# Key scores of a query head placed behind the first half block of the next head, and low halves for the expert product taken inside the second head's selection

**Profiler page.** The page is one execution under the profiler, slowest core; times in us unless marked ns, Lnnn a source line. Parts: engine busy times, 40 slices in busy tenths (PEclk is TensorE's granted clock), DMA queues, the critical chain, the costliest instruction groups (busy, mean ns, idle before and its releaser), DMA issues.

```text
span 1985.0 us, 38174 instructions
## 1 busy us (share of the span) xinstructions
PE 1944.1 (98%) x13914; PEld 1903.4 (96%) x13914; DVE 1373.4 (69%) x2489; ACT 786.0 (40%) x1327; POOL 1038.8 (52%) x807
## 2 busy tenths in 40 slices
PE   7999999999999999999999999999999999999998
PEld 6999998998998999999999999999999999999998
DVE  7555556545499699899997821132358999999997
ACT  5434435334333533443434433344333333333333
POOL 1122123424323777477677677600078888888860
PEclk8999999999999999999999999999999999999998
DMA  6443622221454243344433343655479999999992
GB/s 249 160 156 126 198 93 94 86 85 54 134 177 136 94 139 131 130 134 138 134 130 130 135 138 133 215 193 184 148 270 357 383 385 388 391 383 387 389 395 107
DMA packets 186967, 391.30 MB, mean 197 GB/s; under 512 B 31601, under 2 KB 100881, under 8 KB 186769
## 3 DMA queue, kind: packets, MB, share of 16 engines
q1 hardware_dynamic: 146064, 306.22, 44.0%
q0 software_dynamic: 40832, 84.26, 11.6%
HBM read 322.25 MB, written 68.09 MB: 197 GB/s over the span
## 4 chain that ended last, share of the span: by engine, by line
PE 94%; DVE 3%; ACT 1%; issue 1%; POOL 0%; DMA 0%; SPq 0%; DVEq 0%; ACTq 0%
PE bank L965 28%; PE bank L967 28%; PE bank L966 28%; PE bank L1012 2%; PE bank L1388 1%; PE bank L1021 1%; PE bank L1275 1%; PE bank L1303 1%; DVE sq_sum L1959 1%; PE bank L1035 1%; PE bank L1066 1%; DVE h_lo L1969 0%; POOL h_lo L810 0%; DMA xT<-in_x 0%; DVE memn L2027 0%
## 5 line engine op out<-in xcount | busy, mean ns | idle before, releaser
L965 PE MATMUL bank<-h_hi,u_hi 128*128 128x272 f32 x3056 | 889.3, 291 | 10.8 <-DVE u_lo L1976 2.6
L967 PE MATMUL bank<-h_hi,u_lo 128*128 128x272 f32 x3056 | 885.4, 290 | 0.0
L966 PE MATMUL bank<-h_lo,u_hi 128*128 128x272 f32 x3056 | 880.2, 288 | 0.0
L965 PEld LDWEIGHTS bank<-h_hi,u_hi 128*128 128x128 f32 x3056 | 576.8, 189 | 17.6 <-issue 7.9
L966 PEld LDWEIGHTS bank<-h_lo,u_hi 128*128 128x128 f32 x3056 | 577.2, 189 | 0.5
L967 PEld LDWEIGHTS bank<-h_hi,u_lo 128*128 128x128 f32 x3056 | 575.8, 188 | 0.0
L870 POOL DMA_INDIRECT scratch_gates<-total,gidx x384 | 439.5, 1144 | 165.3 <-issue 115.0
L1815 ACT ACTIVATE u_hi<-wring 128x1024 fp32r<-128x1024 f32 x271 | 286.6, 1058 | 345.6 <-PE bank L967 288.8
L2275 DVE TENSOR_TENSOR u_lo<-wring,u_hi 128x1024 fp32r<-128x1024 f32 x252 | 307.7, 1222 | 155.1 <-ACT u_hi L1815 152.2
L801 POOL TENSOR_TENSOR u_lo<-wring,u_hi 128x1024 fp32r<-128x1024 f32 x65 | 159.7, 2458 | 420.5 <-ACT u_hi L1515 285.6
L965 PE MATMUL bank<-w_hi,u_hi 128*128 128x384 f32 x1016 | 339.4, 334 | 0.0
(11 more groups left out here) (322 smaller groups left out, 1896.7 us busy)
## 6 DMA issues: line engine op xcount, KB each, us to landing
wring<-in_u SPq DMA_DIRECT2D x128, 512.0 KB, 3.4
wring<-in_v SPq DMA_DIRECT2D x128, 512.0 KB, 10.3
scratch_act<-actb SPq DMA_DIRECT2D x128, 272.0 KB, 2.1
scratch_gates<-zeros SPq DMA_DIRECT2D x64, 384.0 KB, 4.5
g<-scratch_gates SPq DMA_DIRECT2D x32, 768.0 KB, 4.8
a<-scratch_act SPq DMA_DIRECT2D x31, 768.0 KB
wring<-in_w_in SPq DMA_DIRECT2D x28, 512.0 KB, 4.3
wring<-in_w_x SPq DMA_DIRECT2D x24, 512.0 KB, 5.0
```

What stands on the lines that cost most here:

```text
L965: pe.matmul(out, whi, xhi, start=first, stop=False)
L966: pe.matmul(out, whi, xlo, start=False, stop=False)
L967: return pe.matmul(out, wlo, xhi, start=False, stop=last)
```

**Starting point.**

| what | value |
|---|---|
| median of three runs | 1986.29 us (1986.2 to 1988.26) |
| the profiled execution's own time | 1986.78 us |
| its span in the profile | 1985.0 us |
| TensorE busy | 1944.1 us (98%) |
| VectorE busy | 1373.4 us (69%) |
| ScalarE busy | 786.0 us (40%) |
| GpSimd busy | 1038.8 us (52%) |
| share of the chain that ended last, by engine | TensorE 94%, VectorE 3%, ScalarE 1%, issue 1% |
| key scores of one head (20 matmul records) | 2.89 us |
| first and last key score record start at | 541.5 and 657.1 us |

**Reference program.**

```python
def peer(h, w_pq, pk1, pk2, u_tab, v_tab):
    ...
        q = (hb @ w_pq).astype(jnp.float32).reshape(PEER_BLOCK, PEER_HEADS, 2, D_KEY // 2)
        s1 = jnp.einsum('tpd,pnd->tpn', q[:, :, 0], pk1.astype(jnp.float32))
        s2 = jnp.einsum('tpd,pnd->tpn', q[:, :, 1], pk2.astype(jnp.float32))
        v1, i1 = lax.top_k(s1, PEER_TOPK)
        v2, i2 = lax.top_k(s2, PEER_TOPK)
        cand = (v1[..., :, None] + v2[..., None, :]).reshape(PEER_BLOCK, PEER_HEADS, PEER_TOPK * PEER_TOPK)
        ...
        sc, pos = lax.top_k(cand, PEER_TOPK)
        e = jnp.take_along_axis(cidx, pos, axis=-1)
        gate = jax.nn.softmax(sc, axis=-1)
        u = jnp.take(u_tab, e, axis=0).astype(jnp.float32)
        act = jax.nn.gelu(jnp.einsum('tpkd,td->tpk', u, hb.astype(jnp.float32)), approximate=False)
        vv = jnp.take(v_tab, e, axis=0).astype(jnp.float32)
        return jnp.einsum('tpk,tpkd->td', gate * act, vv).astype(h.dtype)
```

**Patch.** The key scores of a head no longer follow its second block at once. They come after the first half product of the following head, and those of the eighth head after the first tile of the expert product. ScalarE copies them out right after it has drained that half product (for the eighth head, ahead of the first gelu). The exponential of the first head's gates moves from before the last pair of heads to a place inside it. VectorE subtracts the low halves of `hx` at step 16 of the second head's 19 selection steps instead of after the last. The bulk queue asks for the first gates one tile later.

```diff
@@ -105,6 +105,7 @@
 EXP_AFTER = (0, 1, 6, 12, 18)
 EARLY = 2
 LOW_EVERY = 4.6
+HALVES_AT = 16
 ZEROS = 64
 ZROW = ND * KEYS * KEYS // (ZEROS * P)
 ZW = ZROW // 4
@@ -738,7 +739,7 @@
 
             for j in range(GROUP):
                 first_tile(W0 - 1, j, d["u"], W0, False)
-                if j == 1:
+                if j == 2:
                     for t in range(NTD):
                         sp.wait_ge(scattered[t], 16 * PH * TOPK)
                     load_gates(W0)
@@ -1359,6 +1360,18 @@
                     m = product(out, slot, c, h, c == 0, c == C - 1)
                 m.then_inc(unit_done, 1)
 
+            def key_scores(j, landed, queries, free):
+
+                pe.wait_ge(pk_landed[j], landed)
+                pe.wait_ge(unit_taken, queries)
+                pe.wait_ge(sc_taken, free)
+                for s in range(2):
+                    for t in range(NT):
+                        rows = TILES[t][1]
+                        o = bank[4 + s][:, t * P:(t + 1) * P] if t < 4 else bank[6][0:rows, s * P:(s + 1) * P]
+                        m = pe.matmul(o, qpT[:, s, tile_cols(t)], pk[:, j, s], start=True, stop=True)
+                m.then_inc(sc_ready, 1)
+
             def two_heads(i, first, last):
                 for j in range(2):
                     for s in range(2):
@@ -1378,15 +1391,11 @@
                         else:
                             for h in range(2):
                                 unit(n, 2 * j + s, h, s)
-                    pe.wait_ge(pk_landed[j], i * 16 + 16)
-                    pe.wait_ge(unit_taken, i * 8 + (4 * j + 4 + 4))
-                    pe.wait_ge(sc_taken, i * 2 + (j + 1))
-                    for s in range(2):
-                        for t in range(NT):
-                            rows = TILES[t][1]
-                            o = bank[4 + s][:, t * P:(t + 1) * P] if t < 4 else bank[6][0:rows, s * P:(s + 1) * P]
-                            m = pe.matmul(o, qpT[:, s, tile_cols(t)], pk[:, j, s], start=True, stop=True)
-                    m.then_inc(sc_ready, 1)
+                                if s == 0 and h == 0:
+                                    if j:
+                                        key_scores(0, i * 16 + 16, i * 8 + 8, i * 2 + 1)
+                                    else:
+                                        key_scores(1, i * 16, i * 8 + 4, i * 2)
 
             two_heads(0, True, False)
             with pe.Fori(0, PH // 2 - 2) as i:
@@ -1407,9 +1416,10 @@
                     for h in range(2):
                         unit(g * GROUP + (NPQ + j), j, h, j)
 
-            pe.wait_ge(sc_taken, 1 + PH)
             for j in range(GROUP):
                 first_products(0, j, True)
+                if j == 0:
+                    key_scores(1, 8 * PH, 4 * PH + 4, PH)
             with pe.Fori(0, KEYS // GROUP - U1_GROUPS) as i:
                 for j in range(GROUP):
                     first_products(i + U1_GROUPS, j, False)
@@ -1820,6 +1830,18 @@
                 mine = gexp[:, slice(*EXP_HEADS[unit])].rearrange("p h t k -> p (h t k)")
                 act.activation(mine, mine, ACT.Exp).then_inc(gexp_ready, 1)
 
+            def scores_out(p, first):
+
+                if first:
+                    act.wait_ge(rcol_ready, 2)
+                mine = sc[:, bass.ds(p, 1)].rearrange("p h s t n -> p (h s) t n")
+                for t in range(NT - 1):
+                    for s in range(2):
+                        act.activation(mine[:, s, t], bank[4 + s][:, t * P:(t + 1) * P], ACT.Copy,
+                                       scale=rcol[:, t:t + 1])
+                act.activation(mine[0:TS, :, 4], bank[6][0:TS, 0:2 * P].rearrange("p (s n) -> p s n", s=2),
+                               ACT.Copy, scale=rcol[0:TS, NT - 1:NT]).then_inc(sc_taken, 1)
+
             def two_heads(i, first, last):
                 for j in range(2):
                     for s in range(2):
@@ -1830,10 +1852,17 @@
                             for c in range(C - 1):
                                 act.wait_ge(chunk_free, c + 1)
                                 act.activation(hs[0][:, c], hx[c], ACT.Copy).then_inc(xh_ready, 1)
+                        if last and b == 1:
+                            gate_exp(0)
                         for h in range(2):
                             act.wait_ge(unit_done, i * 8 + (4 + 2 * b + h + 1))
+                            earlier = s == 0 and h == 0 and not (first and j == 0)
+                            if earlier:
+                                act.wait_ge(sc_ready, i * 2 + j)
                             act.activation(qpT[:, s, half(h)], bank[(2 * b + h + 2) % 4][:, 0:HT],
                                            ACT.Copy).then_inc(unit_taken, 1)
+                            if earlier:
+                                scores_out(i * 2 + (j - 1) if j else i * 2 - 1, first and j == 1)
                         if first and b == 0:
                             roots(NORM_FFN)
                             for rows, t in ((slice(0, P), slice(0, NT - 1)), (slice(0, TS), slice(NT - 1, NT))):
@@ -1842,21 +1871,10 @@
                             a.then_inc(rcol_ready, 1)
                         if last and b == 3:
                             act.activation(hs[0][:, C - 1], hx[C - 1], ACT.Copy).then_inc(xh_ready, 1)
-                    act.wait_ge(sc_ready, i * 2 + (j + 1))
-                    if first and j == 0:
-                        act.wait_ge(rcol_ready, 2)
-                    mine = sc[:, bass.ds(i * 2 + j, 1)].rearrange("p h s t n -> p (h s) t n")
-                    for t in range(NT - 1):
-                        for s in range(2):
-                            act.activation(mine[:, s, t], bank[4 + s][:, t * P:(t + 1) * P], ACT.Copy,
-                                           scale=rcol[:, t:t + 1])
-                    act.activation(mine[0:TS, :, 4], bank[6][0:TS, 0:2 * P].rearrange("p (s n) -> p s n", s=2),
-                                   ACT.Copy, scale=rcol[0:TS, NT - 1:NT]).then_inc(sc_taken, 1)
 
             two_heads(0, True, False)
             with act.Fori(0, PH // 2 - 2) as i:
                 two_heads(i + 1, False, False)
-            gate_exp(0)
             two_heads(PH // 2 - 1, False, True)
 
 
@@ -1868,6 +1886,8 @@
 
             for n in range(1, RING - 1):
                 high(4 + 2 * NPQ, n, 16 * (PQ_TURN[n] + NPQ // 4), us[0][n])
+            act.wait_ge(sc_ready, PH)
+            scores_out(PH - 1, False)
 
             def gelu(g, j):
 
@@ -2369,12 +2389,13 @@
                     if waiting is not None and (n == 3 * NT - 1 if waiting == 0 else lows >= GROUP * EXP_AFTER[waiting] + 2):
                         finished(waiting)
                         waiting = None
-                if p == 1:
-                    for c in range(C):
-                        dve.wait_ge(xh_ready, HALVES_FIRST + c + 1)
-                        dve.tensor_tensor(hs[1][:, c], hx[c], hs[0][:, c].bitcast(F32), ALU.subtract).then_inc(xl_ready, 1)
-                    dve.wait_ge(xl_ready, HALVES_FIRST + C)
-                    no_squares()
+                    if p == 1 and n == HALVES_AT:
+                        for c in range(C):
+                            dve.wait_ge(xh_ready, HALVES_FIRST + c + 1)
+                            dve.tensor_tensor(hs[1][:, c], hx[c], hs[0][:, c].bitcast(F32),
+                                              ALU.subtract).then_inc(xl_ready, 1)
+                        dve.wait_ge(xl_ready, HALVES_FIRST + C)
+                        no_squares()
                 if p + 1 == EXP_HEADS[unit][1]:
                     assert waiting is None and lows <= GROUP * EXP_AFTER[unit] + 4
                     dve.sem_inc(dif_ready, 1)
```

**Outcome.** The edit hardly moved the run time (-0.39%).

The changed kernel takes 1979.39 us in the median of seven runs (1978.28 to 1980.27), against 1986.35 us for seven runs of the kernel before (1986.05 to 1988.26). The ratio is 0.9961, with a 95% interval of 0.9952 to 0.9971. The profiled execution took 1978.57 us, with a span of 1976.8 us.

The account below looks back on a forecast made before the run. TensorE was taken to bound 541 to 660 us; 8.6 us of waits less 0.8, 0.4 and 1.0 gives 6.4 us, passed on to the end: 1979.7 us predicted, between 1977.0 and 1983.0.

Parts of the forecast that it names:

- The waits that go: TensorE, 541 to 660 us: its pauses at the key scores, expert product and one weight block, together 8.6 us, would go.
- drains ahead of eight score blocks: Before each head's key scores TensorE waits for ScalarE to drain the last half product: 4.5 us over eight heads, removed.
- the eighth head's copies: Before the expert product TensorE waits 2.6 us for the eighth head's scores to be copied out; removed.
- behind the exponential: TensorE waits once 1.5 us for a rounded weight block behind the first gate exponential; moving the exponential behind it removes this.
- Entering and leaving the scores: On TensorE, entering and leaving each head's key scores should still cost about 0.1 us, 0.8 us in all.
- under 0.5 us of waiting: Wait expected on VectorE's low halves once step 16 gives 7 us back; 0.4 us in the sum.
- the old place of the low halves: Low halves after VectorE's whole selection would be late by several microseconds, with the last query block some 5.5 us earlier.
- The gelu of the first expert tile: Eighth head's copies and table loads precede this gelu; the third tile needs that bank: a new wait of about 1 us.

**Why the prediction was right, and where a step of it was wrong.**

The forecast was 1979.7 us, the measurement 1979.39 us. The mechanism was right in the main; that the sum met the time so closely was partly luck, because its errors cancelled.

**Main cause.** The kernel is faster because TensorE no longer stands still around the key scores. With the first seven heads' scores put back behind their own head, the kernel took 1983.29 us instead of 1979.39, and with the eighth head's alone put back ahead of the expert product 1982.65 us. In the stretch from the second query block to the end of the profiled executions that is 4.6 and 3.7 us, where the change as a whole took 9.4 us from it.

**The waits that go.** The forecast removed 8.6 us: 4.5 for drains ahead of eight score blocks, 2.6 for the eighth head's copies, 1.5 behind the exponential. All of them went. But the term was too small. Counted from matmul start to matmul start, each entry had cost 0.7 us and not 0.56, which makes 5.7 us; four late query blocks had cost 1.2 us; the scores themselves 0.7 us; the block behind the exponential 1.7 us; and behind the 2.6 us wait TensorE had run its next 15 steps at the half clock (granted clock 0.54), another 1.5 us. Together 13.4 us were removed.

**Entering and leaving the scores.** The forecast took 0.8 us off the gain for it, at an estimated 0.1 us a head. That was wrong: the 0.1 us on leaving the scores was in the kernel before as well, and the entry is now no longer than any other step, 0.12 us.

**VectorE.** The forecast was under 0.5 us of waiting; it was 0.60. Right in kind. It also said that the old place of the low halves would be late by several microseconds, since 7 us of selection stand ahead of them. With only that place undone, VectorE ended the low halves 2.7 us later, counted from the start of the stretch, and the stretch took 2.8 us longer. So this held in kind as well. It was not the whole 7 us, as the eight subtractions take 10.2 us when started early, two of them held up by GpSimd, and 7.4 when started late. The wait for the low halves grew by only 0.66 us, because TensorE itself came 2.1 us late in that execution.

**The gelu of the first expert tile.** The forecast was 1 us of waiting for a bank behind copies and table loads; 0.51 us was measured, 0.75 us by the steps. The place was right, the size too large. ScalarE's timeline in the kernel after has the second load that the forecast rested on, and the gelu right behind it:

```profile
663.42 1.28 ACT L1898 ACT_TABLE_LOAD   x1
664.72 0.69 ACT L1898 ACTIVATE actb<-bank 128x272 f32<-128x272 f32 x2
```

**What was not foreseen.** TensorE waits 2.05 us ahead of the last query block. GpSimd makes the low half of that block's weights only after two gate scatters, and these wait 7.7 us for the first head's gates from VectorE. VectorE has those gates 100.2 us behind the second query block's start, against 100.7 before the change, so the sooner TensorE arrives, the longer it waits there. The forecast had it there 5.5 us earlier; it came 8.5 us earlier and started the block 6.4 us earlier. That path was missing from the forecast, at a price of 2.3 us with the slower step behind the wait. With these scatters moved behind the low half the wait was gone and the kernel took 1975.38 us.

**The exponential.** The forecast valued its move at the 1.5 us wait behind it. With the exponential alone put back, that wait did not return, since the weight block no longer stands behind the copies; yet the kernel took 1983.38 us. In the profiled execution GpSimd's low halves then fell on two additions of VectorE's selection and delayed the first gates by some 2.3 us, and the wait ahead of the last query block grew from 2.05 to 5.0 us. The move pays, but here not by the mechanism of the forecast.

Removed 13.4 us instead of 8.6, new waits of 3.9 us instead of 1.4, and no charge of 0.8: the net is 9.5 us instead of 6.4 for the changed stretch. The one profiled span fell by 8.2 us, since the unchanged part ahead took 1.2 us longer in that execution, and the medians fell by 7.0 us.

**What to carry to other kernels.**

Put independent work behind the last product of a group, so that its drain runs under that work, and price the gap from start to start of the bounding engine's instructions rather than by the listed wait. When a change lets one engine arrive earlier, go through every queue that feeds it for an item that waits on another engine's unchanged pace; here two scatters in GpSimd's program held up a product that they had nothing to do with. Changes of this kind don't add up part by part, so undo one part at a time before valuing it.

**What the runs showed of the hardware that was not expected.**

**The half clock after a short wait.** TensorE's granted clock fell to about half for 3.1 to 3.6 us behind waits of 2.56 us (0.54 in the kernel before; 0.51 with the eighth head's scores put back) and 2.63 us (0.51, with the low halves put back), and for 5.6 us behind one of 5.0 us (0.50, with the exponential put back). In the kernel with the eighth head's scores put back another wait of 2.63 us left it at 1.00, and so did the new kernel's 2.05 us. So a wait of this size cost its own length or up to 1.5 us more, and its length alone did not tell which.

**Some VectorE instructions wait for GpSimd's subtraction to end.** A subtraction of GpSimd takes 2.4 us here. In the kernel after, a subtraction of GpSimd lasted from 651.05 to 653.47 us, and two of VectorE's that need 0.71 us each took 3.56 us together. Other two-input instructions and scaled copies were stretched too, such as a copy of 32 x 256 elements from 0.27 to 2.47 us. The Trainium skill, GPSIMD Engine Reference, section Specifications, says that GpSimd shares its SBUF interfaces with VectorE, with contention for VectorE instructions "in a 2-port perf mode or with two SBUF inputs". The Trainium skill, SBUF — State Buffer, section "SBUF: two separate sides", calls it an exclusive lock for the whole instruction. The traces agree: in the case above, VectorE's held-up instruction ends at 654.05 us, after GpSimd's at 653.47. In this kernel it decides when the first gates are ready, by 2.3 us between two orders of ScalarE's work.
